# Softmax row sums inverted once per pair of items instead of once per item

## The diff under test

For every second item VectorE waits until the exponentials of both items of the pair are done and inverts both sums, which lie side by side, with one instruction on two columns. Then it scales the two items one after the other. The reciprocal of the second item is gone (24 of 48), and the wait for the first item's exponentials has become a wait for the second's.

```diff
                 def normalise(t):
                     kind, (_, cols, _, _) = items[t]
                     p = W(BUFFERS[kind][0], 3, 512)[:, t % 3, 0:cols]
-                    dve.wait_ge(S("exp_ready"), n0 + t + 1)
-                    link(dve.reciprocal(inverse_sum(n0 + t), row_sum(n0 + t)))
+                    if t % 2 == 0:
+                        at = (n0 + t) % 8
+                        dve.wait_ge(S("exp_ready"), n0 + t + 2)
+                        link(dve.reciprocal(small[:, 452 + at:454 + at], small[:, 444 + at:446 + at]))
                     dve.tensor_scalar(p, p, inverse_sum(n0 + t), None, ALU.mult).then_inc(S("sums_applied"), 1)
```

## The program it belongs to

```python
def dense_attention(q, k, v):
    s = jnp.einsum('bqhd,bkhd->bhqk', q, k, preferred_element_type=jnp.float32) * (q.shape[-1] ** -0.5)
    p = jax.nn.softmax(s, axis=-1).astype(v.dtype)
    return jnp.einsum('bhqk,bkhd->bqhd', p, v)

# neighbourhood_attention, one row of the grid: 128 windowed and 256 context keys
p = jax.nn.softmax(jnp.concatenate([s_win, s_ctx], axis=-1), axis=-1).astype(v.dtype)

# mla_block_attention, one block of 128 queries, 512 keys
s = (jnp.einsum('bqhd,bkhd->bhqk', qn_b, k_nope) + jnp.einsum('bqhr,bkr->bhqk', qr_b, k_rope)) * scale
p = jax.nn.softmax(s, axis=-1).astype(v.dtype)
return jnp.einsum('bhqk,bkhd->bqhd', p, v)
```

## The kernel as it stood

| | before |
|---|---|
| time, median of 3 runs | 2232.11 us (2230.47 to 2234.59) |
| the profiled execution: time, span | 2234.02 us, 2232.2 us |
| TensorE matmul (PE) busy | 2207.0 us, 99% |
| VectorE (DVE) busy | 1658.6 us, 74% |
| ScalarE (ACT) busy | 649.4 us, 29% |
| granted TensorE clock, mean | 0.998 |
| share of the chain that ended last | PE 91%, DVE 5%, ACT 2%, issue 2% |
| the reciprocals of the change, L2385 | 48, 164 ns median, from 498.3 to 1417.7 us |

### Profiler output for the unedited kernel

One profiled execution on the slowest core, in us unless ns is written; L12 is line 12 of the kernel. 1 busy time (PEld: TensorE's weight loads), 2 busy tenths in 40 slices (PEclk: granted clock), 3 DMA queues, 4 the chain that ended last, 5 costly groups with the idle time before them and its releaser, 6 DMA issues.

```text
span 2232.2 us, 35305 instructions
## 1 busy us (share of the span) xinstructions
PE 2207.0 (99%) x13726; PEld 1817.3 (81%) x13726; DVE 1658.6 (74%) x2875; ACT 649.4 (29%) x1297; POOL 5.4 (0%) x13
## 2 busy tenths in 40 slices
PE   8999999999999999999999999999999999999999
PEld 6888888886888888888888897798888999998327
DVE  5888888647677776688866667587998878876557
ACT  4000000226210100021010024455132576444766
POOL 0000000000000000000000000000000000000000
PEclk9999999999999999999999999999999999999999
DMA  7555554520154444435555533255555433335993
GB/s 290 179 165 173 167 180 162 195 76 12 58 177 146 146 139 151 135 127 174 169 169 181 170 122 114 76 168 189 187 194 170 161 105 105 125 108 224 365 347 144
DMA packets 91727, 359.64 MB, mean 161 GB/s; under 512 B 10176, under 2 KB 11456, under 8 KB 84176
## 3 DMA queue, kind: packets, MB, share of 16 engines
q1 hardware_dynamic: 90784, 351.42, 47.3%
q0 software_dynamic: 816, 6.51, 0.7%
HBM read 356.83 MB, written 1.05 MB: 160 GB/s over the span
## 4 chain that ended last, share of the span: by engine, by line
PE 91%; DVE 5%; ACT 2%; issue 2%; DMA 0%; SPq 0%; DVEq 0%; ACTq 0%
PE lin L2784 20%; PE lin L2786 19%; PE lin L2785 19%; PE lin L2797 6%; PE lin L2795 4%; PE lin L3472 3%; PE pair L3472 3%; PE pair L3202 2%; PE lin L3234 1%; PE lin L2803 1%; PE lin L2805 1%; PE lin L2804 1%; PE lin L2793 1%; PE lin L2990 1%; PE lin L2986 1%
## 5 line engine op out<-in xcount | busy, mean ns | idle before, releaser
L2784 PE MATMUL lin<-h_all,whi 128*128 128x512 f32 (+1 forms) x1616 | 580.8, 359 | 0.6 <-DVE wlo L2025 0.6
L2785 PE MATMUL lin<-h_all,whi 128*128 128x512 f32 (+1 forms) x1616 | 575.0, 356 | 0.0
L2786 PE MATMUL lin<-h_all,wlo 128*128 128x512 f32 (+1 forms) x1616 | 575.0, 356 | 0.0
L2025 DVE TENSOR_TENSOR wlo<-raw_all,whi 128x1024 fp32r<-128x1024 f32 (+2 forms) x429 | 513.2, 1196 | 33.8 <-ACT whi L1833 13.8
L2784 PEld LDWEIGHTS lin<-h_all,whi 128*128 128x128 f32 x1616 | 305.0, 189 | 47.6 <-issue 1.8
L2785 PEld LDWEIGHTS lin<-h_all,whi 128*128 128x128 f32 x1616 | 305.1, 189 | 43.3
L2786 PEld LDWEIGHTS lin<-h_all,wlo 128*128 128x128 f32 x1616 | 305.0, 189 | 43.3
L2024 DVE CAST whi<-raw_all 128x1024 fp32r<-128x1024 f32 (+1 forms) x324 | 217.6, 672 | 104.5 <-PE lin L2786 79.3
L2511 DVE CUSTOM_DVE_ANT_0 std_all<-raw_all,cond_rows 128x1024 f32<-128x1024 f32 x224 | 273.6, 1221 | 3.3
L2784 PE MATMUL lin<-a_all,whi 128*128 128x512 f32 (+1 forms) x716 | 253.9, 355 | 0.6 <-ACT work L1940 0.3
L2785 PE MATMUL lin<-a_all,whi 128*128 128x512 f32 (+1 forms) x716 | 252.4, 353 | 0.0
(11 more groups left out here) (536 smaller groups left out, 2985.1 us busy)
## 6 DMA issues: line engine op xcount, KB each, us to landing
raw_all<-w_up SPq DMA_DIRECT2D x176, 512.0 KB, 3.9
raw_all<-w_mod SPq DMA_DIRECT2D x128, 512.0 KB, 3.3
raw_all<-w_down SPq DMA_DIRECT2D x64, 512.0 KB, 3.7
split_pairs<-w_exp SPq DMA_DIRECT2D x22, 1024.0 KB, 7.5
work<-w_exp SPq DMA_DIRECT2D x16, 1024.0 KB, 7.2
raw_all<-w_down SPq DMA_DIRECT2D x32, 384.0 KB, 3.5
raw_all<-w_b_qk SPq DMA_DIRECT2D x24, 512.0 KB, 4.0
raw_all<-w_b_conv SPq DMA_DIRECT2D x24, 512.0 KB, 3.3
```

The source lines that it names most:

```text
L2025: dve.tensor_tensor(wlo[s][:, 0:n], r[:, 0:n], whi[s][:, 0:n].bitcast(F32), ALU.subtract)\
L2784: pe.matmul(out_, a, hi[n], start=start and n == 0, stop=False)
L2785: pe.matmul(out_, a, lo[n], start=False, stop=False)
L2786: ins = pe.matmul(out_, b, hi[n], start=False, stop=stop and n == len(cols) - 1)
```

## On the chip

About level: a run takes 0.14% more time than it did.

The kernel became slower by a little: 2236.40 us median after (2233.51 to 2237.46, 22 runs) against 2233.11 us before (2230.47 to 2234.59, 22 runs). The ratio is 1.0014 with a 95% interval of 1.0008 to 1.002, that is 3.1 us longer (1.8 to 4.5).

The account below looks back on a forecast made before the run. TensorE bounds the whole, with a VectorE-ScalarE loop level with it in windowed and context softmaxes. Losses 1.4 + 0.8 + 1.35 + 0.3 = 3.8 us give 2235.9 us, range 2233.2 to 2239.0; within 0.2% 0.60.

Parts of the forecast that it names:

- Windowed pairs: Three windowed pairs without slack: the reciprocal starts 0.67 us later and saves a 0.20 step, so each loses 0.47, 1.4 together.
- The slack: Four windowed pairs: VectorE's 0.28 us wait for scores absorbs part of the 0.47 delay, leaving 0.19 each, 0.8 together.
- Context pairs: Five context pairs, mostly without idle time before their maxima: start 0.47 us later, saving 0.20, net 0.27 each, 1.35 together.
- The turn to the context items and the last pair: The turn from windowed to context items and the last pair: about 0.3 us longer together.
- MLA at no cost: MLA softmaxes: TensorE limits by far, VectorE idles 2.69 us before its maxima, so a delay of 0.47 vanishes.
- the 0.1 us that was allowed for the last pair: Last MLA pair: perhaps 0.1 us lost, the exception to the delay vanishing in MLA.
- TensorE's slack would be gone: Late transposes delay scores: eight pairs lose 0.47 us and eight 0.27, 5.9 in all, 2238 us; chance of slower 0.37.
- the 24 steps would be a gain of 4.8 us: VectorE's 24 saved steps of 0.20 us all count, if exponentials are done early: 2227 us; chance of faster 0.03.

## Looking back

### Why the prediction was right, and which of its terms were too large

- **The direction and the size of the whole.** The prediction was a loss of 3.8 us to 2235.9 us; measured were 2236.40 us and 3.1 us (1.8 to 4.5) by the ratio, 3.3 us by the medians. The loss lies where it was placed: the loop of windowed and context items took 49.66 us instead of 46.34. The closeness of the two end times is in part luck, since the loss was put 0.5 us too high and the time before, known from 3 runs then, 1.0 us too low (2232.11 against 2233.11 in 22 runs).
- **The main cause.** One reciprocal for two sums can start only when the second exponential is done. Before, the first item was inverted and scaled while ScalarE made the second exponential; now that scaling comes behind it, and VectorE, which takes its instructions in order, begins the next pair's maxima later. With the wait alone moved and all 48 reciprocals kept, the loop took 52.51 us, 6.17 more than before; sharing one reciprocal takes 2.85 of that back, and 3.32 are left. With the second reciprocal removed (the second item scaled by the inverse sum of the first) and no wait added the loop took 45.50 us, only 0.84 less. So the instruction that was saved had hardly cost anything, and the wait that bought the saving cost much more.
- **Where the 3.32 us lie.** The loop is cut at the scores behind the first pair and at the first maxima of later pairs, of which these are VectorE's rows, first before, then after:

```profile
504.01 0.70 DVE L2372 CUSTOM_DVE_ANT_0 pair<-pair,work 128x512 f32<-128x512 f32 x1 [1.38 <-PE pair L3202]
...
507.68 0.69 DVE L2372 CUSTOM_DVE_ANT_0 pair<-pair,work 128x512 f32<-128x512 f32 x1
...
510.55 0.69 DVE L2372 CUSTOM_DVE_ANT_0 pair<-pair,work 128x512 f32<-128x512 f32 x1
...
516.25 0.49 DVE L2386 TENSOR_SCALAR work<-work,small 128x512 f32<-128x512 f32 x1
516.88 0.70 DVE L2372 CUSTOM_DVE_ANT_0 pair<-pair,work 128x512 f32<-128x512 f32 x1
...
523.10 0.70 DVE L2372 CUSTOM_DVE_ANT_0 pair<-pair,work 128x512 f32<-128x512 f32 x1
...
531.06 0.75 DVE L2366 TENSOR_REDUCE small<-pair 128x1 f32<-128x256 f32 x2 [0.21 <-PE pair L3202]
...
540.96 0.75 DVE L2366 TENSOR_REDUCE small<-pair 128x1 f32<-128x256 f32 x2
```

```profile
502.45 0.70 DVE L2372 CUSTOM_DVE_ANT_0 pair<-pair,work 128x512 f32<-128x512 f32 x1 [1.38 <-PE pair L3204]
...
506.52 0.69 DVE L2372 CUSTOM_DVE_ANT_0 pair<-pair,work 128x512 f32<-128x512 f32 x1
...
509.78 0.69 DVE L2372 CUSTOM_DVE_ANT_0 pair<-pair,work 128x512 f32<-128x512 f32 x1
...
522.83 0.69 DVE L2372 CUSTOM_DVE_ANT_0 pair<-pair,work 128x512 f32<-128x512 f32 x1
...
530.91 0.76 DVE L2366 TENSOR_REDUCE small<-pair 128x1 f32<-128x256 f32 x2
...
542.10 0.75 DVE L2366 TENSOR_REDUCE small<-pair 128x1 f32<-128x256 f32 x2
```

| part of the loop, us | before | after | longer | predicted |
|---|---|---|---|---|
| first three windowed pairs | 3.96, 3.67, 2.87 | 4.35, 4.07, 3.26 | 1.18 | 1.4 |
| next four windowed pairs | 12.55 | 13.05 | 0.50 | 0.8 |
| last windowed and first two context pairs | 7.96 | 8.08 | 0.12 | 0.3 with the last pair |
| next five context pairs | 9.90 | 11.19 | 1.29 | 1.35 |
| last context pair, to the first weight matmul | 4.30 | 4.53 | 0.23 | in the 0.3 above |

The first part begins at the end of the first pair's second exponential (498.92 before, 496.97 after); the 1.13 us from the scores behind it to their maxima are the same in both and left out. Measured is 3.32 us in all, predicted 3.8.

- **Windowed pairs: the mis-sized term.** The prediction took 0.67 us of later start less one step of 0.20, that is 0.47 us for each pair without slack. Measured were 0.39 to 0.40. The 0.47 held a short wait of the kernel before: its second reciprocal began 0.47 us after the first scaling because it waited for the second exponential, while two scalings follow each other at 0.40 in the kernel after (0.80 from the first scaling to the next maximum). In a plainer form: before and after, a reciprocal begins as soon as the second exponential is done (0.03 us behind the end of ScalarE's read of the sum, 512.78 to 512.81 before and 512.01 to 512.04 after). Before, one scaling follows it, after, two. The loss is the pace of one scaling, 0.40 us, and the reciprocal that vanished is the one that was hidden.
- **The slack: the other mis-sized term.** Slack is the idle time ahead of a pair's maxima, in which a delay vanishes. Four windowed pairs were to lose 0.47 less an idle time of 0.28, that is 0.19 each. The 0.28 is the idle time of one of them; the other three stood idle only 0.14 to 0.16 us before (as from 516.74 to 516.88). Counted from start to start, with 0.40 for a scaling, the slack was 0.36 us in that one and 0.23 to 0.24 in the three, and so they lost 0.04 and 0.15 to 0.16.
- **Context pairs.** The 0.27 us predicted for each of five was measured as 0.26: their period went from 1.98 to 2.24 us. Here too the price is one scaling, which on 256 columns has a pace of 0.27.
- **The turn to the context items and the last pair** were put at 0.3 together without a row to work it out from, and took 0.35. That this came so close is luck: of the three pairs at the turn the first lost 0.40 us, and the second won 0.29 of it back, as the wait for scores behind it fell from 0.68 to 0.20 us.
- **MLA at no cost.** VectorE still stood idle 2.30 us ahead of a pair's maxima instead of 2.69. With the change made in MLA alone the time was 1.0002 of before (0.9993 to 1.0011) and a pair's period stayed at 5.59 us. Nor did the 0.1 us that was allowed for the last pair show: from the loop of windowed and context items to the first weight matmul after MLA it was 878.65 us before and 878.61 after.
- **The two other outcomes named.** That TensorE's slack would be gone and every pair lose its full delay (5.9 us) did not come true: the transposes did begin later, but, one wait of 0.20 us at the turn apart, the scores were there when VectorE asked for them. That the 24 steps would be a gain of 4.8 us fell with the run that removed them without the wait: it gained 0.84 us in the loop and nothing in MLA.

The Trainium skill, in "VectorE: DVE Perf Modes", section "Rules for kernel authors", advises for chained VectorE work to minimise the number of instructions, not of semaphores. The runs here agree only where VectorE limits: fewer reciprocals were worth 2.85 us once the wait made VectorE's loop the limit, 0.84 us where the loop was left as it was, and with the wait that they cost here they lost 3.32 us. The Trainium skill says in "Perfetto Trace Analysis", section "Optimizing Scalar/DVE Operations", that where ScalarE or VectorE is not saturated but makes other engines idle, breaking instructions up may let work be completed sooner. This kernel is such a case: in the loop after the change VectorE is busy for 34.80 of 49.66 us and TensorE's transposes wait 3.6 us for its rows, and the form with one reciprocal for each item is 3.32 us shorter there.

### What to carry to other kernels

Before merging two small instructions, see for which input each of them waited: a merged one starts with the later of them, and everything behind the earlier one moves too. Here the price was one scaling in each turn of the loop that had no idle time, and the instruction that was saved lay in the shadow of another engine. Ask of every instruction removed whether it stood on the loop that sets the period, and of a delay how much idle time stands ahead of the next step: the same edit cost 0.40 us in a windowed pair without slack, 0.26 us in a context pair and nothing in MLA.

### What was not expected of the hardware

A scaling of 128x512 has a duration of 0.48 us in the records, but another VectorE instruction can begin 0.40 us after it began, and two of them together are shown as 0.88 us; a reciprocal of 0.16 to 0.17 us, whose end is waited for, takes 0.20 us of the sequence, whether it has one column or two (164 and 166 ns median). So for a chain of instructions the distance from start to start is the price, and it must be read where nothing else is waited for. The prediction's 0.47 us was read where something was.
